# First attention stage: order of TensorE's work within a step, and GpSimd's mLSTM results in parts

### What does this kernel compute?

```python
# mLSTM result, per head
h = h * lax.rsqrt(jnp.mean(h * h, axis=-1, keepdims=True) + EPS)
h = h.reshape(B, S, M_W) * hn_g
y_m = (h + skip * cu) * silu(mz)
# softmax branch: 6 heads of 64, blocks of 128 queries against their own and the previous block
scores = einsum(q, k) * A_DH ** -0.5 + alibi
probs = softmax(concatenate([scores, sink]))[..., :-1]
y_a = einsum(probs, v) * silu(az)
# stick-breaking branch: 4 heads of 64, 128 queries against all keys up to them
z = einsum(q, k) * S_DH ** -0.5
suffix = reverse_cumsum(log_sigmoid(-z)) - log_sigmoid(-z)
y_s = einsum(exp(log_sigmoid(z) + suffix), v) * silu(sz)
y = concatenate([y_m, y_a, y_s]) @ w_out
```

### Which lines change?

TensorE's step becomes: stick scores, first two groups of stick transposes, softmax outputs, other groups of stick transposes, softmax transposes, softmax scores, stick outputs. GpSimd's work on the mLSTM results, which took one root over 32 columns at step 2 and one of 8 row tiles in each step from 2 on, becomes 40 parts, five for each row tile (the first with a root over 4 columns), of which each step from 3 on takes four, after its mask. ScalarE's late squares of the last two row tiles move from steps 0 and 1, ahead of the exponentials, to steps 2 and 3, behind the copies.

```diff
@@ -980,7 +980,7 @@
             sem(f"swa_{n}") for n in ("qk", "bias", "exp", "pv", "out"))
         nsink = col[:, 292:298]
         turn_full, turn_free, d_vec = sem("turn_full"), sem("turn_free"), sem("d_vec")
-        pool_vec, rms_ready = sem("pool_vec"), sem("rms_ready")
+        pool_vec = sem("pool_vec")
 
         def stick_groups(u):
 
@@ -1048,36 +1048,36 @@
                     pool.wait_ge(st_tanh, score_chunks(u)[-1][0] + 1)
                     nc.gpsimd.affine_select(own, own, [[0, 2], [-1, P]], ALU.is_gt, -1.0, 0, 1).then_inc(st_mask, 1)
 
-                def cell_rms():
-
-                    pool.wait_ge(sq_done, TT * MH)
-                    nc.gpsimd.tensor_scalar(rt_m, ms_m, 1.0 / MD, EPS, ALU.mult, ALU.add).then_inc(rms_ready, 1)
-                    pool.wait_ge(rms_ready, 1)
-                    nc.gpsimd.tensor_tensor(rt_m, rt_m, root_power.to_broadcast([P, TT * MH]), ALU.pow).then_inc(rms_ready, 1)
-                    pool.wait_ge(rms_ready, 2)
-                    nc.gpsimd.tensor_tensor(ms_m, rt_m, rec_m, ALU.mult).then_inc(rms_ready, 1)
-                    pool.wait_ge(rms_ready, 3)
-
-                def cell_result(n):
-
-                    ht = h_m[:, n]
-                    rows_of = ht.rearrange("p h e -> p (h e)")
-                    nc.gpsimd.tensor_tensor(ht, ht, ms_m[:, MH * n:MH * (n + 1)].unsqueeze(2).to_broadcast([P, MH, MD]),
-                                            ALU.mult).then_inc(pool_vec, 1)
-                    pool.wait_ge(pool_vec, 3 * n + 1)
-                    nc.gpsimd.tensor_tensor(rows_of, rows_of, hn_g[:, :], ALU.mult).then_inc(pool_vec, 1)
-                    pool.wait_ge(pool_vec, 3 * n + 2)
-                    nc.gpsimd.tensor_tensor(rows_of, rows_of, keys[:, n].rearrange("p h e -> p (h e)"), ALU.add).then_inc(pool_vec, 1)
-                    pool.wait_ge(pool_vec, 3 * n + 3)
-                    nc.gpsimd.tensor_tensor(g_all[:, n, 0:MW], g_all[:, n, 0:MW], rows_of, ALU.mult)
+                def cell_part(n, part):
+                    step = 7 * n
+                    heads = slice(MH * n, MH * (n + 1))
+                    ht, rows_of = h_m[:, n], h_m[:, n].rearrange("p h e -> p (h e)")
+                    if part == 0:
+                        pool.wait_ge(sq_done, min(TT, max(n + 1, 1)) * MH)
+                        nc.gpsimd.tensor_scalar(rt_m[:, heads], ms_m[:, heads], 1.0 / MD, EPS, ALU.mult, ALU.add).then_inc(pool_vec, 1)
+                        pool.wait_ge(pool_vec, step + 1)
+                        nc.gpsimd.tensor_tensor(rt_m[:, heads], rt_m[:, heads], root_power.to_broadcast([P, MH]), ALU.pow).then_inc(pool_vec, 1)
+                        pool.wait_ge(pool_vec, step + 2)
+                        nc.gpsimd.tensor_tensor(ms_m[:, heads], rt_m[:, heads], rec_m[:, heads], ALU.mult).then_inc(pool_vec, 1)
+                    elif part == 1:
+                        pool.wait_ge(pool_vec, step + 3)
+                        nc.gpsimd.tensor_tensor(ht, ht, ms_m[:, heads].unsqueeze(2).to_broadcast([P, MH, MD]), ALU.mult).then_inc(pool_vec, 1)
+                    elif part == 2:
+                        pool.wait_ge(pool_vec, step + 4)
+                        nc.gpsimd.tensor_tensor(rows_of, rows_of, hn_g[:, :], ALU.mult).then_inc(pool_vec, 1)
+                    elif part == 3:
+                        pool.wait_ge(pool_vec, step + 5)
+                        nc.gpsimd.tensor_tensor(rows_of, rows_of, keys[:, n].rearrange("p h e -> p (h e)"), ALU.add).then_inc(pool_vec, 1)
+                    else:
+                        pool.wait_ge(pool_vec, step + 6)
+                        nc.gpsimd.tensor_tensor(g_all[:, n, 0:MW], g_all[:, n, 0:MW], rows_of, ALU.mult).then_inc(pool_vec, 1)
 
                 pool.wait_ge(hn_in, 16)
                 for i in range(NP):
                     own_mask(i)
-                    if i == 2:
-                        cell_rms()
-                    if 2 <= i < TT + 2:
-                        cell_result(i - 2)
+                    for part in range(4 * i - 12, min(4 * i - 8, 5 * TT)):
+                        if part >= 0:
+                            cell_part(part // 5, part % 5)
 
             @block.tensor
             def _(pe):
@@ -1117,9 +1117,9 @@
                         pe.wait_ge(turn_free, t - 1)
                     return ps[:, 4 + t % 2, :]
 
-                def stick_transposes(u):
+                def stick_transposes(u, first, last):
                     n = u // 2
-                    for g, (b0, b1) in enumerate(stick_groups(u)):
+                    for g, (b0, b1) in list(enumerate(stick_groups(u)))[first:last]:
                         pe.wait_ge(st_scan, 2 * u + (2 if b1 > n + 1 else 1))
                         made = free_turn(turn_of["stick", u, g])
                         for b in range(b0, b1):
@@ -1164,14 +1164,16 @@
                 for i in range(NP + 3):
                     if i < NP:
                         stick_scores(i)
+                    if 2 <= i < NP + 2:
+                        stick_transposes(i - 2, 0, 2)
+                    for m in swa_pair(i - 3):
+                        swa_outputs(m)
+                    if 2 <= i < NP + 2:
+                        stick_transposes(i - 2, 2, 4)
+                    for m in swa_pair(i - 2):
+                        swa_transposes(m)
                     if swa_pair(i):
                         swa_scores(i)
-                    if 2 <= i < NP + 2:
-                        stick_transposes(i - 2)
-                    for m in swa_pair(i - 2):
-                        swa_transposes(m)
-                    for m in swa_pair(i - 3):
-                        swa_outputs(m)
                     if i >= 3:
                         stick_outputs(i - 3)
 
@@ -1234,8 +1236,6 @@
                 for i in range(NP + 2):
                     if i < NP:
                         tanhs(i)
-                    if i < 2:
-                        late_squares(TT - 2 + i)
                     before = swa_pair(i - 1)
                     if before:
                         swa_exps(before[0])
@@ -1245,6 +1245,8 @@
                         swa_exps(before[1])
                     for m in swa_pair(i - 2):
                         copy_probs(m)
+                    if 2 <= i < 4:
+                        late_squares(TT - 4 + i)
                     if i < LATE_KEEP:
                         keeps(i)
```

### What did one profiled run look like?

The page is one execution under the profiler, slowest core; times in us unless marked ns, Lnnn a source line. Parts: engine busy times, 40 slices in busy tenths (PEclk is TensorE's granted clock), DMA queues, the critical chain, the costliest instruction groups (busy, mean ns, idle before and its releaser), DMA issues.

```text
span 1110.3 us, 16563 instructions; the slowest of 8 cores (1101.8 to 1110.3 us)
## 1 busy us (share of the span) xinstructions
PE 1002.8 (90%) x6723; PEld 861.5 (78%) x6723; DVE 627.3 (56%) x1246; ACT 338.1 (30%) x641; POOL 183.6 (17%) x283
## 2 busy tenths in 40 slices
PE   1799999999999987888799978899999699999897
PEld 1278899778998765666678875788898479999897
DVE  1745222345530567868795644899799751146531
ACT  3253223432632665565422232200001343010001
POOL 1000000000000528600400000078880000000000
PEclk9999999999999978999899998899999798999999
DMA  9834232223222300022500085260077100899930
GB/s 256 295 137 167 79 111 77 86 86 115 85 77 60 80 1 1 2 77 77 193 1 1 1 259 201 76 228 1 1 249 283 52 1 28 290 307 333 346 124 19
DMA packets 27167, 134.96 MB, mean 122 GB/s; under 512 B 6390, under 2 KB 8261, under 8 KB 21845
## 3 DMA queue, kind: packets, MB, share of 16 engines
q1 hardware_dynamic: 26581, 133.37, 35.4%
q10 hardware_dynamic: 288, 0.54, 0.2%
q0 software_dynamic: 224, 0.01, 0.2%
HBM read 131.80 MB, written 0.52 MB: 119 GB/s over the span
## 4 chain that ended last, share of the span: by engine, by line
PE 31%; DVE 13%; DMA 5%; ACT 1%; issue 1%; SPq 0%; DVEq 0%; ACTq 0%
PE ps L1613 7%; PE ps L1824 7%; PE ps L2060 4%; DMA weight_ring<-in_up 3%; PE ps L1963 3%; PE ps L1854 3%; DVE relu_dots L2322 2%; DMA own_rope_tables<-in_own_rope 2%; DVE conv_T L2393 2%; PE ps L2034 2%; DVE conv_sums L2393 2%; PE ps L1837 1%; DVE w_out_low L1675 1%; PE ps L1995 1%; PE ps L2011 1%
## 5 line engine op out<-in xcount | busy, mean ns | idle before, releaser
L553 DVE TENSOR_TENSOR w_in_low<-w_in_ring,w_in_high 128x1024 fp32r<-128x1024 f32 (+2 forms) x52 | 61.2, 1186 | 157.9 <-ACT w_in_high L439 157.4
L360 PE MATMUL ps<-w_in_high,h_split 128*128 128x256 f32 x576 | 125.5, 286 | 0.0
L360 PEld LDWEIGHTS ps<-w_in_high,h_split 128*128 128x128 f32 x576 | 98.1, 194 | 0.1
L365 PE MATMUL ps<-h_split,w_in_high 128*128 128x512 f32 (+2 forms) x336 | 96.2, 394 | 1.6 <-DVE h_split L546 1.6
L1824 PE MATMUL ps<-own_h_T,weight_ring 128*128 128x130 f32 (+1 forms) x704 | 89.4, 290 | 4.2 <-DVE own_h_T L2241 4.2
L1824 PEld LDWEIGHTS ps<-own_h_T,weight_ring 128*128 128x128 f32 x704 | 88.3, 196 | 6.1 <-DVE own_h_T L2241 4.5
L439 ACT CAST w_in_high<-w_in_ring 128x1024 fp32r<-128x1024 f32 (+2 forms) x52 | 52.8, 1019 | 86.9 <-DMA w_in_ring<-in_w_in 86.7
L1824 PE MATMUL ps<-h_T,weight_ring 128*128 128x130 f32 x640 | 72.5, 275 | 5.5 <-DMA weight_ring<-in_up 5.5
L1824 PEld LDWEIGHTS ps<-h_T,weight_ring 128*128 128x128 f32 x640 | 71.9, 190 | 6.0 <-issue 6.0
L365 PEld LDWEIGHTS ps<-h_split,w_in_high 128*128 128x128 f32 (+2 forms) x336 | 61.0, 182 | 18.2 <-issue 2.0
L360 PE MATMUL ps<-w_in_low,h_split 128*128 128x256 f32 x192 | 55.0, 286 | 0.0
(11 more groups left out here) (427 smaller groups left out, 2102.3 us busy)
## 6 DMA issues: line engine op xcount, KB each, us to landing
weight_ring<-in_win SPq DMA_DIRECT2D x12, 2048.0 KB, 9.3
w_in_ring<-in_w_in SPq DMA_DIRECT2D x44, 512.0 KB, 4.5
weight_ring<-in_up SPq DMA_DIRECT2D x11, 2048.0 KB, 12.6
down_side<-in_down SPq DMA_DIRECT2D x10, 704.0 KB, 14.2
w_mod_shift_scale<-in_w_mod SPq DMA_DIRECT2D x3, 2048.0 KB, 23.7
weight_ring<-in_down SPq DMA_DIRECT2D x3, 1408.0 KB, 8.4
w_mod_gate<-in_w_mod SPq DMA_DIRECT2D x4, 1024.0 KB, 7.7
w_out_raw<-in_w_out SPq DMA_DIRECT2D x2, 2048.0 KB, 8.4
```

The source lines that it names most:

```text
L360: mm = nc.tensor.matmul(ps[:, b + i // 2, WIDE * (i % 2):WIDE * (i % 2 + 1)], h[:, k, P * i:P * (i + 1)], w, start=start, stop=stop)
L365: mm = nc.tensor.matmul(ps[0:width, b + g, :], w[:, first:first + width], h[:, k, :], start=start, stop=stop)
L553: nc.vector.tensor_tensor(w_tile(w_parts_in[1], v, k0, k1), w_tile(w_ring, v, k0, k1), w_tile(w_parts_in[0], v, k0, k1).bitcast(F32), ALU. ...
```

### How long did it take before?

| | us |
|---|---|
| median of 3 runs (lowest, highest) | 1119.9 (1119.63, 1121.3) |
| the profiled execution's own time | 1112.15 |
| its span on the slowest core (core 2) | 1110.3 |
| spans of the 8 cores | 1101.8 to 1110.3, clock 0.957 to 0.967 |
| TensorE busy over the span | 1002.8 (90%) |
| VectorE, ScalarE, GpSimd busy | 627.3, 338.1, 183.6 |
| the stage on core 2 | from about 405 to 534 us |
| TensorE idle before stick transposes (L1127) | 6.4 |
| TensorE idle before softmax transposes (L1135) | 4.7 |
| TensorE idle before softmax scores (L1111) | 4.4 |
| TensorE idle before softmax outputs (L1146) | 3.7 |

### Did it help?

The edit cost 1.9% of the run time.

The changed kernel took 1140.15 us (median of 5 runs, 1133.37 to 1201.95) against 1119.9 us; the ratio of undisturbed runs is 1.0187 with a 95% interval of 1.013 to 1.0244. The forecast was 1122 us, 1116 to 1130. The profiled execution took 1139.02 us, its slowest core 1137.2 us.

A forecast was written before the change was run, and what follows sets the result against it. TensorE was taken to bound most steps, VectorE close behind. Start -3.5 us, loop +5 and last steps -2 gave about -0.5; 2.5 for a lower clock was added: 1122 us, range 1116 to 1130.

The forecast's parts named there:

- What bounds the stage: In the stage from 405 to 534 us, TensorE bounds most steps, with VectorE only a little behind.
- The main cause: TensorE's softmax outputs wait for VectorE's results and the next scores stand behind them, closing a one-step loop where two were.
- The length of a turn: One round of the TensorE and VectorE loop: 8.7 to 9.0 us, against a step of 7.1 us before.
- the cost of the loop: Time lost to the one-step loop between TensorE and VectorE in steps 6 to 11: 5 us in all.
- Steps 6 and 7: First steps charged for the loop: each loses about 1.5 us.
- steps 8 to 11: Steps already 8.4 to 9.3 us long: each loses about 0.5 us to the loop as products grow.
- the price of the clock: TensorE idles 1.6 to 2.6 us in each step of the loop, which may drop its clock: 2.5 us added.
- steps 12 to 15: Steps without softmax scores: they give back about 2 us of waits for copies.
- The gain at the start: Up to step 5, spreading root and squares shortens TensorE's 3.68 us idle and slow matmuls behind it: 3 to 4 us gained.

### Why was the prediction wrong?

The forecast was 1122 us, 2 us more than before; the kernel took 1140 us. The stage in question goes from TensorE's first stick scores to its first transpose of the gates: 128.5 us before and 150.9 us after, in the median of the 8 cores.

**What bounds the stage.** The forecast had TensorE as the bound in most steps with VectorE close behind. That held for the kernel of before. In the changed kernel neither is: they take turns in a loop, on core 0 with TensorE idle 23.4 us before its softmax outputs and VectorE 41.4 us before its maxima.

**The main cause, and it was named.** With the softmax scores behind the softmax outputs, each of TensorE's steps waits for VectorE's results, and VectorE can only begin the work ahead of these results when it has made the maxima of the scores of the step before. The order alone, with GpSimd's and ScalarE's work as before, made the stage 154.9 us (128.5 before). With VectorE's results moved ahead of its keeps and first product, and TensorE's new order untouched, it fell to 118.9 us; with only the scores put back to their early place, to 127.2 us. So the loop is shown from both of its sides.

**The length of a turn was right, the cost of the loop was not.** The forecast had 8.7 to 9.0 us a turn at the full clock for the first steps; measured on one core, 8.93 us (VectorE 4.8, TensorE 3.9, and 0.2 for the handovers). What the loop costs at the full clock is seen where ten idle transposes ahead of each wait held the clock from step 4 on. There, on one core, steps 5 to 11 took 487.92 - 422.61 = 65.3 us, against 478.73 - 422.74 = 56.0 us with the old order and the new GpSimd parts. Steps 6 and 7 lost 1.4 and 1.8 us (1.5 each forecast), and steps 8 to 11 lost 0.6 to 1.2 each, 3.6 in all, where 0.5 each was forecast: with the growing products the loss was put too low by almost half. The rest of the 9.3 us, 2.5 us, was lost in step 5 (8.82 against 6.28 us), where the forecast had only a gain: it let the loop begin at step 6, and it holds from step 4 on.

**The step that failed: the price of the clock.** The forecast saw that TensorE would idle 1.6 to 2.6 us in each turn and that its clock might fall, and added 2.5 us. The idle came about as forecast (1.2 to 2.9 us from step 5 on); the price of the clock was some 15 us. The stage is 150.9 us in the median of the cores and 136 us on the two cores with the idle partly filled where the clock held; by core the difference is 10 to 22 us. In the changed kernel the granted clock of core 0 is 0.79, 0.82 and 0.83 in three stretches from 440 to 550 us; before it was 1.00 from 440 to 520. A turn with TensorE's part at 1.2 GHz takes 11.43 us instead of 8.93, since that part lies in the loop in full. So 2.5 us is the price of one such turn, and the clock fell 5 to 11 times on each core after the first 13 us of the stage: the size per fall fits, their number was left out. The kernel of before had shown such a fall with a single wait, of 3.68 us on its slowest core. The Trainium skill, "TensorE: Matmul & The Clock Gate", Part 1, has a gate that passes half of the clock's pulses when the engine has been idle and all of them when it has been busy. The trace agrees on the half: on core 2 the granted clock was 0.50 from 454 to 459 us, and scores took 2.08 us there against 1.14; but the engine was never idle for more than 3.1 us at a time. How the price splits between slower matmuls and longer waits wasn't tried apart.

**The second step that failed: steps 12 to 15.** The forecast gave back 2 us there, since without softmax scores the outputs between the transposes would only cover waits for copies. But the early outputs close a loop of their own. VectorE's step begins with the stick result, which waits for TensorE's last matmuls of the step before; then come keeps and the first product (1.1 and 2.0 us at that size) and only then the softmax results that the outputs wait for. Core 2 of the changed kernel, VectorE and TensorE in step 13:

```profile
511.04 0.35 DVE L1276 SCALAR_TENSOR_TENSOR stick_gates_T<-ps,col,stick_gates_T 128x128 f32<-128x128 f32 x1 [3.61 <-PE ps L1158]
...
515.56 1.97 PE L1146 MATMUL ps<-av_sv,swa_probs_T 128*128 128x64 f32 x16 [1.87 <-DVE gates L1269]
```

TensorE waited 1.65 to 1.87 us in steps 12 to 14, which at the full clock took 9.62, 9.86 and 8.69 us against 9.45, 8.69 and 8.03 before: 2 us lost and not gained. With the scores early again, this loop was seen alone, with waits of 1.46 to 1.86 us.

**The gain at the start was half right.** GpSimd's parts and the late squares alone take the stage from 128.5 to 124.0 us, a little more than the 3 to 4 us credited. In the changed kernel nothing of it is left by step 5, which starts 24.3 to 26.4 us in, against 24.3 to 25.8 before: the loop already holds in step 4, where a wait of 1.5 to 3.1 us stands in place of the 2.4 to 4.6 us of before.

The sum, in the stage: the parts give 4.5 us, the loops at the full clock take about 12 (136 against 124), the clock some 15; measured 22 us in the stage and 20 in the time. These are differences from one kernel to the next, so they add up by themselves; the split rests on the 136 us of two cores.

### What carries over to other kernels?

When work is reordered on one engine, write down for each wait which instruction of the other engine releases it and in which step, and count the steps round the circle: an edge that went over two steps and now goes over one turns slack into a bound of the sum of both engines' parts. Each order is to be judged with that of its partner. With GpSimd's new parts in all three, the stage is 124.0 us with TensorE's old order, 150.9 us with the new one and VectorE's results late in its step, and 118.9 us with the new one and the results first. Whether the early results would have helped the old order as well wasn't tried. Where a loop leaves TensorE idle again and again, reckon with the lower clock for the work that lies in the loop, and not with the full one.

### What did the runs show of the hardware?

Waits of TensorE of 1.6 to 2.6 us, once in each turn of 10 to 13 us, went with a granted clock of 0.79 to 0.82 over stretches of 40 us (core 0 of the changed kernel, 440 to 520 us). In the kernel of before one such fall on each core came during or just after a single wait of 2.4 to 4.6 us. But such waits don't always bring the clock down: on core 2 of the changed kernel they were 1.4 to 2.3 us in steps 10 to 14, and the granted clock was 1.00 from 481 to 549 us. What decides between the two isn't shown. Work that nothing needs made the stage shorter: 110 transposes of a constant, about 0.13 us each, took 10 us off its median. And the fall is not the same on all cores of one launch: of the changed kernel four cores had stages of 146.5 to 148.5 us and four of 153.3 to 158.3, where the kernel of before had all eight within 2 us.
